# One feed-forward unit's second chunk as eight plain block products, its token sums moved behind it, and the norm sum inside the second product

**Trace summary.** How to read it: one execution, slowest core, us unless ns; L and a number is a source line. 1 busy time by engine, 2 the same in 40 slices (tenths; PEclk the granted TensorE clock), 3 DMA queues, 4 the chain that set the end, 5 groups by cost and what they waited for, 6 DMA issues and landing times. The chain is left out here.

```text
span 2735.2 us, 46731 instructions
## 1 busy us (share of the span) xinstructions
PE 2565.3 (94%) x18103; PEld 2340.2 (86%) x18103; DVE 1731.7 (63%) x3391; ACT 1040.3 (38%) x2285; POOL 993.9 (36%) x966
## 2 busy tenths in 40 slices
PE   5999977788998999999999989898989999999999
PEld 4777755566798999999999978678989999999999
DVE  6589999887347444445566666785574445446665
ACT  5445426676513332333211341695232333232110
POOL 5499700000214443444212367312243444333220
PEclk8999989999999999999999999999989999999999
DMA  5122330111201222222433212201012222224222
GB/s 169 30 88 75 117 124 29 42 42 44 96 1 44 73 81 80 76 72 72 140 96 96 63 56 100 74 31 47 1 52 83 76 71 79 84 87 135 83 89 87
DMA packets 126893, 204.11 MB, mean 75 GB/s; under 512 B 14352, under 2 KB 52112, under 8 KB 126544
## 3 DMA queue, kind: packets, MB, share of 16 engines
q1 hardware_dynamic: 108736, 177.77, 20.5%
q10 hardware_dynamic: 17936, 23.35, 2.4%
HBM read 151.64 MB, written 49.43 MB: 74 GB/s over the span
## 5 line engine op out<-in xcount | busy, mean ns | idle before, releaser
L1816 POOL TENSOR_TENSOR ring_lo<-raw,ring_hi 128x512 fp32r<-128x512 f32 x132 | 180.7, 1369 | 460.0 <-ACT ring_hi L1612 460.0
L2409 DVE TENSOR_TENSOR xT<-xT,bank 128x352 f32<-128x352 f32 (+1 forms) x432 | 226.5, 531 | 160.4 <-PE bank L984 160.4
L982 PE MATMUL bank<-hT_hi,ring_hi 128*128 128x352 f32 (+1 forms) x864 | 282.2, 327 | 0.0
L984 PE MATMUL bank<-hT_hi,ring_lo 128*128 128x352 f32 (+1 forms) x864 | 282.0, 326 | 0.0
L1056 PE MATMUL s_banks<-ring_hi,act_hi 128*128 128x512 f32 (+2 forms) x632 | 247.2, 391 | 26.2 <-POOL ring_lo L686 15.2
L1816 POOL TENSOR_TENSOR ring_lo<-s_sum,ring_hi 128x512 fp32r<-128x512 f32 x176 | 226.4, 1297 | 68.2 <-ACT ring_hi L1612 68.2
L1872 POOL TENSOR_TENSOR ring_lo<-raw,ring_hi 128x512 fp32r<-128x512 f32 x88 | 115.3, 1340 | 360.9 <-ACT ring_hi L1617 360.9
L1058 PE MATMUL s_banks<-ring_lo,act_hi 128*128 128x512 f32 (+2 forms) x632 | 238.8, 378 | 0.0
L1057 PE MATMUL s_banks<-ring_hi,act_lo 128*128 128x512 f32 (+2 forms) x632 | 238.6, 378 | 0.0
L1299 PE MATMUL s_banks<-act_hi,ring_hi 128*128 128x272 f32 x704 | 207.0, 294 | 5.3 <-DVE c_sum L2028 5.3
L1299 PE MATMUL bank<-act_hi,ring_hi 128*128 128x272 f32 x704 | 203.2, 289 | 7.0 <-DVE c_sum L2028 7.0
(11 more groups left out here) (228 smaller groups left out, 7803.3 us busy)
## 6 DMA issues: line engine op xcount, KB each, us to landing
raw<-in_w_up SPq DMA_DIRECT2D x176, 256.0 KB, 2.9
scratch_h<-h_out_buf SPq DMA_DIRECT2D x88, 272.0 KB, 2.2
raw<-in_w_down SPq DMA_DIRECT2D x88, 256.0 KB, 3.6
h_raw_even<-scratch_h SPq DMA_DIRECT2D x22, 544.0 KB, 6.1
h_raw_odd<-scratch_h SPq DMA_DIRECT2D x22, 544.0 KB, 7.0
raw<-in_w_even SPq DMA_DIRECT2D x40, 256.0 KB, 2.7
raw<-in_w_out SPq DMA_DIRECT2D x32, 256.0 KB, 2.8
scratch_cq<-p_out ACTq DMA_DIRECT2D x18, 256.0 KB, 2.0
```

The lines of the kernel that those rows point to most:

```text
L982: pe.matmul(out, w_hi, x_hi, start=first, stop=False)
L984: return pe.matmul(out, w_lo, x_hi, start=False, stop=last)
L1816: pool.tensor_tensor(ring_lo[:, 8 + j, :], src, ring_hi[:, 8 + j, :].bitcast(F32), ALU.subtract).then_inc(wu_lo, 1)
L2409: dve.tensor_tensor(x, x, ps[:, 0:w], ALU.add).then_inc(dn_add, 1)
```

**Timings so far.**

| what | value |
|---|---|
| median of 3 runs | 2737.36 us (2734.79 to 2737.44) |
| profiled execution, its own time | 2736.99 us |
| its span in the trace | 2735.2 us |
| mean granted TensorE clock | 0.975 |
| TensorE matmul busy | 2565.3 us, 94% of the span |
| VectorE busy | 1731.7 us, 63% |
| ScalarE busy | 1040.3 us, 38% |
| GpSimd busy | 993.9 us, 36% |

**Computes.**

```python
def rmsnorm(x, g):
    x32 = x.astype(jnp.float32)
    y = x32 * lax.rsqrt(jnp.mean(x32 * x32, axis=-1, keepdims=True) + EPS)
    return (y * g.astype(jnp.float32)).astype(x.dtype)

def swiglu(x, w_in, w_out):
    gate, up = jnp.split(x @ w_in, 2, axis=-1)
    return (jax.nn.silu(gate) * up) @ w_out

    # every layer, for the prompt (hp) and the sample (hs)
    hp = hp + mix_p          # mix_p = attention output @ w_out
    hp = hp + swiglu(rmsnorm(hp, norm_ffn[layer]), w_ffn_in[layer], w_ffn_out[layer])
```

**Change tried.**

- Chunk 1 of unit 0 is computed by eight plain block products (`PLAIN`), which need no token sums. For them the ring gets the weight block a21 (index 7) in the slot of index 5, and the weights of unit 1 are made in the order 1, 3, 4, 0, 2, 5, 6.
- The token sums T1 to T4 of chunk 1 and their parts are made on ScalarE and VectorE while chunk 1 of unit 0 and chunk 0 of unit 1 run; chunk 1 of unit 1 uses them first. T1's high and low parts take the place of quad 3's first half in `act_hi` and `act_lo`.
- `pe_norm_sum` of quad 3 stands inside product 1 of unit 0, chunk 0 (it stood between products 0 and 1). `pe_norm_spread` of the other quads stands after the first operand tile of the third output tile (it stood after the second output tile).
- In VectorE's program the residual add of a tile now stands behind the other work of its step; the weight sums S3 and S4 stand behind the last accumulation of squares.
- The rows of `w_out` are laid out so that a slice of the ring serves one output tile, and the weights of the units move from ring slots 8 to 14 to slots 0 to 6; the addresses of the small buffers change with them.

```diff
+PLAIN = [(0, "B11", 0), (2, "B21", 0), (5, "B11", 2), (6, "B21", 2), (0, "B12", 1), (2, "B22", 1), (5, "B12", 3),
+         (6, "B22", 3)]
+PLAIN_LAST = {0: 4, 2: 5, 5: 6, 6: 7}
+W_ORDER = [[0, 1, 2, 3, 4, 5, 6, 7], [1, 3, 4, 0, 2, 5, 6], [0, 1, 2, 3, 4, 5, 6]]
...
 def pe_out_project
+                    g, x = g0 + m // 4, 2 * (m % 4) + k // 4
+                    if v < KT and k % 4 == 0:
+                        pe.wait_ge(lo_done, split_no(first_slice[g] + x))
...
+                    if q and v % KT == 2 and k == 1:
+                        pe_norm_spread(pe, n_norm, q - 1)
                 mm.then_inc(out_mm, 1)
                 if q and v % KT == 0:
                     pe_norm_sum(pe, n_norm, q - 1)
-                if q and v % KT == 1:
-                    pe_norm_spread(pe, n_norm, q - 1)
...
 def pe_ffn
+            def product(out, fresh, stop, j, name, c, inside):
+                for k in range(4):
+                    x_hi, x_lo = token_operand(name, c, k)
+                    w_hi, w_lo = ring_hi[:, j, P * k:P * k + P], ring_lo[:, j, P * k:P * k + P]
+                    pe.matmul(out, w_hi, x_hi, start=(fresh and k == 0), stop=False, skip_group_check=not fresh)
+                    pe.matmul(out, w_hi, x_lo, start=False, stop=False, skip_group_check=not fresh)
+                    mm = pe.matmul(out, w_lo, x_hi, start=False, stop=(stop and k == 3), skip_group_check=not fresh)
+                    if inside and k == 0:
+                        pe_norm_sum(pe, n_norm, QUADS - 1)
+                mm.then_inc(up_mm, 1)
+
+            def plain_products():
+                pe.wait_ge(y_made, 32 * layer + 24)
+                for i, (j, name, b) in enumerate(PLAIN):
+                    if i == 0:
+                        pe.wait_ge(y_lo, 5 * layer + 5)
+                    elif i == 1:
+                        pe.wait_ge(y_lo_last, 4 * layer + 1)
+                    elif i == 2:
+                        pe.wait_ge(wu_lo, weight_no(layer, 0, 7))
+                    elif i in (4, 5):
+                        pe.wait_ge(y_lo_last, 4 * layer + i - 2)
+                    product(bank(4 + b)[:, 0:QW], i % 2 == 0, True, j, name, 1, False)
...
-            for u in range(FUNITS):
+            up(0, 0)
+            plain_products()
+            for u in range(1, FUNITS):
                 up(u, 0)
                 up(u, 1)
...
 def pool_out_project, pool_ffn
             y_lo_part(pool, layer, 1, 0, y_lo)
+            y_lo_part(pool, layer, 1, 1, y_lo)
             pool_norm_rstd(pool, n_norm, 2)
-            y_lo_part(pool, layer, 1, 1, y_lo)
+            t_lo_part(pool, layer, 0, 2, t4_lo_made)
             for j in range(4):
                 pool_weight_lo(pool, layer, 0, j)
             y_lo_part(pool, layer, 2, 0, y_lo)
-            for j in range(4, 7):
+            pool_norm_rstd(pool, n_norm, 3)
+
+        def pool_ffn(pool, layer):
+            for j in (4, 5, 6, 7):
                 pool_weight_lo(pool, layer, 0, j)
-            pool_norm_rstd(pool, n_norm, 3)
-            y_lo_part(pool, layer, 2, 1, y_lo)
-            y_lo_part(pool, layer, 3, 0, y_lo)
...
 def dve_out_project
+                if q == 2 and i == 4:
                     dve_t(dve, layer, 0, 0)
+                if q == 2 and i == 6:
+                    dve_t(dve, layer, 0, 1)
+                if q == 3 and i in (1, 2):
+                    dve_t(dve, layer, 0, i + 1)
+                if q == 3 and i >= 2:
+                    norm_y(2, ((0,), (1, 2), (3,), (4,), (5,), (6, 7))[i - 2])
-                if v >= 28:
-                    for x in ((1, 2), (), (3,), (4,))[v - 28]:
-                        dve_s(dve, layer, 0, x)
+                if i == 5 and q == 3:
+                    dve_s(dve, layer, 0, 1)
+                    dve_s(dve, layer, 0, 2)
+                elif i == 6 and q == 3:
+                    t_lo_part(dve, layer, 0, 0, t_lo_made)
+                add(v)
             dve_out_acc(dve, n_norm, KT * QUADS - 1)
...
 def dve_ffn
-            dve_t_lo(dve, layer, 0, 0)
+            dve_s(dve, layer, 0, 3)
             dve_norm_var(dve, n_norm, 3)
-            dve_t_lo(dve, layer, 0, 1)
+            t_lo_part(dve, layer, 0, 1, t_lo_made)
             dve_norm_diag(dve, n_norm, 3)
-            dve_t_lo(dve, layer, 0, 2)
-            for k in range(4):
+            dve_s(dve, layer, 0, 4)
+            for k in range(3):
                 dve_norm_y(dve, layer, n_norm, 3, k)
-            dve_t(dve, layer, 1, 0)
             sums(0, 0, (1, 2))
+            dve_norm_y(dve, layer, n_norm, 3, 3)
+            sums(0, 0, (3,))
+            y_lo_part(dve, layer, 2, 1, y_lo_last)
             for k in range(4, KT):
                 dve_norm_y(dve, layer, n_norm, 3, k)
-            sums(0, 0, (3,))
+            y_lo_part(dve, layer, 3, 0, y_lo_last)
+            y_lo_part(dve, layer, 3, 1, y_lo_last)
+            sums(0, 0, (4, 5))
+            dve_s(dve, layer, 1, 1)
+            dve_s(dve, layer, 1, 2)
+            sums(0, 0, (6, 7))
+            dve_t(dve, layer, 1, 0)
+            dve_s(dve, layer, 1, 3)
             dve_t(dve, layer, 1, 1)
-            y_lo_part(dve, layer, 3, 1, y_lo_last)
+            dve_s(dve, layer, 1, 4)
             dve_t(dve, layer, 1, 2)
-            sums(0, 0, (4,))
+            plain_halves()
             dve_t(dve, layer, 1, 3)
-            dve_t_lo(dve, layer, 1, 0)
-            sums(0, 0, (5,))
-            dve_t_lo(dve, layer, 1, 1)
-            sums(0, 0, (6, 7))
-            dve_t_lo(dve, layer, 1, 2)
+            t1_lo_part(dve, layer)
+            t_lo_part(dve, layer, 1, 0, t_lo_made)
+            sums(1, 0, (1, 2, 3))
+            t_lo_part(dve, layer, 1, 1, t_lo_made)
+            t_lo_part(dve, layer, 1, 2, t_lo_made)
+            sums(1, 0, (4, 5, 6, 7))
```

More of the change, by code:

```diff
@@ L385, in build @@
         blk = 4 * QW * 4
+        small_off = 7 * slot
+        t_hi_off = small_off + 3 * QW * 4
+        s_off = t_hi_off + 3 * blk
         T_NAMES = ("T2", "T3", "T4")
@@ L590, in linear_groups, with out_groups @@
             return out
+        def out_groups(w):
+            return [[(w[:, 8 * h + k, :], SW) for k in range(8)] for h in range(2)]
         groups = (linear_groups(a["w_even"], [g[1] for g in EVEN_GROUPS]) +
-                  linear_groups(a["w_out0"], [512, 512]) +
+                  out_groups(a["w_out0"]) +
                   linear_groups(a["w_odd"], [g[1] for g in ODD_GROUPS]) +
-                  linear_groups(a["w_out1"], [512, 512]))
+                  out_groups(a["w_out1"]))
         EVEN0, OUT0, ODD0, OUT1 = 0, 6, 8, 11
@@ L612, in split_no, with t_hi_no, t_lo_no, plain @@
             return i + 1 - UP_SLICES * sum(i >= ffn_slice[x] + UP_SLICES for x in range(2))
+        T_HI = [(0, 2), (0, 0), (0, 1), (1, 0), (1, 1), (1, 2)]
+        T_LO = [(0, 0), (0, 1), (1, 0), (1, 1), (1, 2)]
+        def t_hi_no(layer, c, x):
+            return len(T_HI) * layer + T_HI.index((c, x)) + 1
+        def t_lo_no(layer, c, x):
+            return len(T_LO) * layer + T_LO.index((c, x)) + 1
         def product_no(layer, u, c, j):
-            return 14 * (FUNITS * layer + u) + 7 * c + j + 1
+            return 14 * (FUNITS * layer + u) + 7 * c + j + 1 + layer + (u > 0)
+        def plain(u, c):
+            return u == 0 and c == 1
         def weight_no(layer, u, j):
-            return 7 * (FUNITS * layer + u) + j + 1
+            return 7 * (FUNITS * layer + u) + W_ORDER[min(u, 2)].index(j) + 1 + layer + (u > 0)
+        def copy_no(layer, u, c):
+            return chunk_no(layer, u, c) - layer - (2 * u + c > 1)
+        def weight_source(j):
+            return raw[:, {0: 0, 2: 3, 6: 2, 7: 1}[j], :] if j in (0, 2, 6, 7) else s_sum[{1: 0, 3: 1, 4: 0, 5: 1}[j]][:, :]
         def s_no(layer, u, x):
@@ L840, in up @@
                     eng.wait_ge(s_made, s_no(layer, u - 1, 3))
+                    if u == 1 and x:
+                        eng.wait_ge(wu_lo, weight_no(layer, 0, 7))
+                    if u == 2 and x == 0:
+                        eng.wait_ge(wu_lo, weight_no(layer, 1, 0))
                 else:
@@ L1255, in pe_ffn, with first_operands @@
             db = 24 * FGROUPS * layer
[L1257 to L1271, removed]
+            def first_operands(u, c, j):
+                if c == 0 and j in (0, 2):
+                    pe.wait_ge(y_lo, 5 * layer + j // 2 + 1)
+                elif c == 0 and j == 1:
+                    pe.wait_ge(y_lo, 5 * layer + 3)
+                elif c == 0 and j == 5:
+                    pe.wait_ge(y_lo, 5 * layer + 4)
+                elif c == 0 and j == 6:
+                    pe.wait_ge(t4_lo_made, layer + 1)
+                elif c and j == 1:
+                    pe.wait_ge(y_lo_last, 4 * layer + 4)
+                elif j in (3, 4, 6):
+                    pe.wait_ge(t_lo_made, t_lo_no(layer, c, {3: 0, 4: 1, 6: 2}[j]))
@@ L1288, in up @@
                     if j == 2:
-                        pe.wait_ge(p1_copied, chunk_no(layer, u, c))
```

(116 more changed lines are left out.)

91 lines of the change are left out of this document (46 added, 45 removed).

**Estimate beforehand.** The prediction took TensorE to bound the kernel first, and VectorE where TensorE stops. At most 32.4 us to be had, 2.9 us for added products and 5 us left over: -32.4 + 2.9 + 5 = -24.5 us, 2713 us, range 2703 to 2728.

**Outcome.** Run time went down by 0.92%.

The changed kernel takes 2712.78 us (median of 6 runs, 2711.24 to 2715.44) beside 2736.40 us (6 runs, 2734.05 to 2738.08) for the kernel before. The ratio is 0.9908, with a 95% interval of 0.9896 to 0.9921. The profiled execution has a span of 2709.5 us where the one before had 2735.2 us.

What follows compares the result with a forecast made beforehand.

Steps and rivals of the forecast that it cites:

- 22.8 us of idle time: TensorE's idle time in the two layers: 10.5 us for the sum of squares, 7.0 and 5.3 us for the block sums.
- 9.6 us of low clock: Slow matmuls after TensorE's idle times: at least 4.8 us per layer, 9.6 in two if layer 0 is like layer 1.
- 2.9 us for the added products: Cost on TensorE of one product more in each layer, 24 matmuls in all, at 0.119 us.
- 5 us for what would be left: Left for the chain add, square, accumulate, rstd, spread, and for what remains of the first block sum's wait.
- the waits named there: TensorE's waits for the sum of squares (10.5 us) and the block sums (7.0 and 5.3 us), in two layers.
- 0.119 us per matmul: TensorE's matmul time at clock 1.00, from 42 matmuls in a window of 5.00 us.
- each idle time is paid twice: After TensorE's idle times the granted clock is low: 60 matmuls take 12.0 us, and would take 7.1 at 0.119 us.
- the accumulation right behind the last add shortens the wait for the squares: Accumulation of squares put right behind the last residual add; TensorE's 10.5 us wait shrinks, the chain short but not hidden.
- VectorE has enough slack without the second chunk's token sums: VectorE, full at 5.00 of 5.00 us mid-stretch, gets enough slack with those sums off it until some 15 products queue.
- The forecast's rival, that the waits only move: TensorE waits as long as before, behind GpSimd's weight splits; two products and one split per layer added: 2743 us; slower, 0.04.

Runs made afterwards that it cites:

- run 3194: Not a run's label: "run" is a verb here; the later units run 3194 matmuls in 400 us, in the kernel before 3182.

**Why the prediction was right, and which of its steps were not.**

The main cause of the measured gain: from the last residual add of the projection to the block sums of unit 1, the time is set by VectorE's list of work, its waits included, and the change made that list shorter. Before the change VectorE's last add began at 1984.95 us in layer 1, and its block sum of unit 1's second chunk stood here:

```profile
2043.37 0.44 DVE L2028 TENSOR_TENSOR c_sum<-u_sum,bank 128x272 f32<-128x272 f32 x1
```

After the change the two are:

```profile
1971.56 0.43 DVE L2427 TENSOR_TENSOR xT<-xT,s_banks 128x272 f32<-128x272 f32 x1
2019.29 0.44 DVE L2125 TENSOR_TENSOR c_sum<-u_sum,bank 128x272 f32<-128x272 f32 x1
```

That is 47.7 in place of 58.4 us; in layer 0 it is 51.7 in place of 58.0 us. Together these are 17.0 of the 25.7 us between the two profiled executions. The last add itself comes 2.3 us earlier in the two layers together, counted from the first add of the projection. That the list sets the time is shown by eight additions on VectorE that nothing reads: 3.78 us per layer, 7.6 us in all, made the kernel before 6.3 us slower and the changed kernel 5.1 us (7.9 us by the ratios to the kernel before). The new order of the norm chain alone shortened the list by 7.2 us, and the kernel before became 8.6 us faster. With the change's other parts alone (the plain products, the later token sums and what goes with them) it became 17.2 us faster. Keeping TensorE busy in its longest wait gave nothing that could be measured (ratio 0.9999, 0.9990 to 1.0008).

**The forecast was 2713 us, the time is 2712.78 us; several of its terms were off and cancelled.** The forecast took 22.8 us of idle time and 9.6 us of low clock as the most to be had, 2.9 us for the added products and 5 us for what would be left. By the two traces the waits named there fell from 22.8 to 5.6 us, but 6.4 us of a new wait came in, so that 12.0 us were left and not 5. The wait for the spread of the norm, which the forecast left out, fell from 5.8 to 1.4 us. In the stage of the change, from the projection's first residual add to unit 2's first block sums, TensorE's busy time fell by only 3.5 us (0.3 more in layer 0, 3.9 less in layer 1). With 24 matmuls added, 3.0 us at 0.125 us, the low clock gave back some 6.5 us and not 9.6. So the stage became 19.3 us shorter, where the forecast had 24.5. What made up for it stands in no term of the forecast: 3.0 us in the later units, and in the two traces 3.4 us ahead of the change, where executions differ by as much. That the forecast came within 1 us is therefore luck; its direction and the order of its size are not. A smaller point: 0.119 us per matmul comes from counting those that reach over a window's edge; 400 us hold 3182 before the change, 0.126 us each.

**The step that each idle time is paid twice, once more by the low clock behind it, was right as bookkeeping and not shown as a cause.** The matmuls behind the waits did run at 1.2 GHz, and part of that time came back. But with 36 extra matmuls in the kernel before, in its wait for the squares, the clock stayed at 1.00 behind that wait, TensorE came sooner to the spread of the norm, waited 3.17 us there with a low clock behind it (0.54), and the time did not change. In the kernel before, speeding TensorE up there moved its idle time and its slow matmuls, and shortening VectorE's list brought the time down. The Trainium skill (TensorE: Matmul & The Clock Gate, "What's actually happening") has the engine fall to 1.2 GHz when idle; the trace agrees, with 16 matmuls in 3.62 us at a granted clock of 0.50 behind an idle time of 5.2 us. What it costs has to be read from what follows. For the changed kernel no run holds the clock up, and there it may well cost time: its two layers have the same work, but layer 0, where the clock fell behind the wait for the squares, needs 4.0 us more than layer 1 for the stretch above (51.7 and 47.7 us). VectorE itself waits there for the spread, 1.54 us in place of 0.22, and 1.85 in place of 0.47 us ahead of the first weight sum of unit 1; how much of the 4.0 us is the clock's is open.

**The step that the accumulation right behind the last add shortens the wait for the squares was right, with a finer reason.** The profile named the accumulation on VectorE as the releaser, but it came late since ScalarE's last square stood behind two weight splits, the first of those waited for the weight sum S4, and S4 took 2.55 us beside a GpSimd subtraction. With S4 moved behind the accumulation it took 0.68 us, and VectorE came from the last add to the block sum of chunk 1 of unit 0 in 32.0 in place of 35.9 us in layer 1 and in 32.2 in place of 35.5 us in layer 0; 8.6 us were measured. TensorE's idle time hardly changed in that run (168.4 in place of 169.9 us over the whole span): in layer 1 the wait of 5.2 us for the squares went and the next wait grew from 2.9 to 6.0 us. Read as TensorE's waits, nearly nothing was gained.

**The step that VectorE has enough slack without the second chunk's token sums was right in direction and too hopeful.** With the plain products, the later token sums and what goes with them alone the kernel was 17.2 us faster. But VectorE is still full in the window of layer 1 where TensorE waits now (5.00 of 5.00 us), and additional work on it still comes out at the end.

**The forecast's rival, that the waits only move, held for a part.** A wait of 6.4 us in two layers did appear at unit 1, at a weight made by GpSimd. Making that weight one place earlier took this wait away, and 7.3 us of other waits, for VectorE's sums and for a copy on ScalarE, stood in place of 7.8; the time of 2710.12 us is not told apart from the changed kernel's. So the order of these weights is not shown to bound it; the same wait grew by 4.1 and 3.8 us when VectorE got 3.78 us more to do.

What stays open: the 17.2 us of the change without its norm order were not taken apart into the plain products, the moved token sums, the other moves within VectorE's list and the new ring slots. About 3 us of them lie in the later units, which run 3194 matmuls in 400 us in place of 3182 at the same clock; why, no run shows.

**What to carry to other kernels.**

When one engine feeds several waits of another in a row, those waits are not separate costs: find the engine that is full over the stretch, and measure its list of work from its first operation to the last one that somebody waits for. A cheap test of such a bound is some dead work on the suspected engine: here 7.6 us of it cost 5 to 8 us. Busy work on the engine that waits tests the other side, but look where its idle time and its low clock went before reading it. And take the books of a gain by stage: of the 10.3 us by which TensorE's busy time fell, only 3.5 lay where the change acts. That the 3.0 us of added matmuls paid for themselves is likely, since the change without its norm order gained 17.2 us, but the products were not run by themselves.

**What the runs showed of the hardware.**

The same VectorE addition (S4, 128 x 512) took 2.55 us beside a GpSimd subtraction of 2.48 us, in layer 0 2.56 us, and 0.68 us where GpSimd stood idle:

```profile
1985.64 2.48 POOL L1810 TENSOR_TENSOR act_lo<-t_full,act_hi 128x1088 fp32r<-128x1088 f32 x1 [3.41 <-ACT act_hi L1382]
```

Two of GpSimd's splits of unit 1 took 2.34 us beside VectorE's token sums, where they take 1.3 to 1.4 us in the mean. The Trainium skill (GPSIMD Engine Reference, Specifications) says that the two share their interfaces to SBUF, with contention for VectorE instructions that have two SBUF inputs, as the VectorE additions here have; the trace agrees, and here it delayed a chain by some 2 us in the kernel before.

An idle time of TensorE of 2.1 us was followed by a mean granted clock of 0.67 over the window of 10 us in layer 0 (830 to 840 us of the changed kernel), and by 1.00 in layer 1 (1975 to 1980 us): the same wait does not always cost the clock.
